# Moving VectorE's split of a gated weight piece ahead of the softmax reciprocal in the odd attention heads

## What was changed

In the odd heads VectorE's split of the gated piece (the second one of the head before, plus two) goes from behind the reciprocal to between the head's maximum and its reciprocal. Nothing else is changed; which engine splits which piece stays as it was, so that the call does something in heads 1, 3 and 5 (pieces 3, 6 and 9 of the gated ones) and nothing in head 7, whose piece is GpSimd's.

```diff
 
             for u in range(AH):
                 maxima(u)
+                if u % 2:
+                    lo_w(N_GATED + GATED_AT[u - 1][-1] + AHEAD)
                 inverse(u)
                 if u == 1:
                     low_s(0)
                 if u % 2:
-                    lo_w(N_GATED + GATED_AT[u - 1][-1] + AHEAD)
                     if u >= 3:
                         gated((u - 3) // 2)
                 elif u:
```

## The computation

```python
def gqa_block_attention(q, k_all, v_all):      # 8 query heads, 2 key heads, 1280 keys
    s = jnp.einsum('bqgrd,bkgd->bgrqk', qi, k_all).astype(jnp.float32) * scale
    p = jax.nn.softmax(s, axis=-1)
    return jnp.einsum('bgrqk,bkgd->bqgrd', p.astype(v_all.dtype), v_all)
...
y_ret = retention_branch(ret_q, kx, vx, ret_g, log_gamma, ctx_states)
y_att = gqa_block_attention(qxa, k_all, v_all) * jax.nn.silu(att_g)
y = jax.nn.sigmoid(mg_ret) * (y_ret @ w_o_ret) + jax.nn.sigmoid(mg_att) * (y_att @ w_o_att)
out = y @ w_out
x_new = x + gate[:, None] * out
```

## Baseline

| | before |
|---|---|
| median of 3 runs | 491.53 us (488.55 to 493.65) |
| the profiled execution, time | 490.2 us |
| its span on the slowest core (7) | 488.0 us (all cores 479.2 to 488.0) |
| TensorE busy | 443.5 us, 91% |
| VectorE busy | 255.6 us, 52% |
| ScalarE busy | 278.3 us, 57% |
| GpSimd busy | 186.8 us, 38% |
| the chain that ended last | PE 56%, DMA 15%, DVE 9%, ACT 9%, issue 5%, POOL 4% |

### One profiled run, no edit

One profiled execution on the slowest core, in us unless ns is written; L12 is line 12 of the kernel. 1 busy time (PEld: TensorE's weight loads), 2 busy tenths in 40 slices (PEclk: granted clock), 3 DMA queues, 4 the chain that ended last, 5 costly groups with the idle time before them and its releaser, 6 DMA issues.

```text
span 488.0 us, 5106 instructions; the slowest of 8 cores (479.2 to 488.0 us)
## 1 busy us (share of the span) xinstructions
PE 443.5 (91%) x1972; PEld 339.3 (70%) x1972; DVE 255.6 (52%) x270; ACT 278.3 (57%) x380; POOL 186.8 (38%) x107
## 2 busy tenths in 40 slices
PE   2987998989999999999686999999899999998696
PEld 0111566767888888888475888887788888786475
DVE  0245536552345334145886277547583244576965
ACT  2894776652434341238677768739936553666830
POOL 0005110043665474000815565607977591413000
PEclk9998599899999999999979999999999999999899
DMA  7999269642432421288946444657555476799741
GB/s 227 297 322 338 86 213 308 215 190 73 154 116 86 148 101 66 106 258 285 269 192 226 172 143 146 230 132 266 162 179 210 152 279 257 236 310 342 279 171 44
DMA packets 22644, 97.39 MB, mean 200 GB/s; under 512 B 2646, under 2 KB 6616, under 8 KB 13658
## 3 DMA queue, kind: packets, MB, share of 16 engines
q1 hardware_dynamic: 21600, 96.42, 58.8%
q10 hardware_dynamic: 1020, 0.64, 0.6%
HBM read 88.67 MB, written 8.39 MB: 199 GB/s over the span
## 4 chain that ended last, share of the span: by engine, by line
PE 56%; DMA 15%; DVE 9%; ACT 9%; issue 5%; POOL 4%; SPq 1%; POOLq 0%; ACTq 0%; DVEq 0%
PE ps L1342 39%; PE ps L1610 9%; DMA w_raw<-stream_dram 8%; DVE w_lo L983 6%; DMA ada<-ada_dram 5%; ACT w_hi L631 4%; PE ps L1354 3%; PE ps L1385 3%; DMA hn_raw<-h_rows 2%; PE ps L1376 2%; ACT soft L853 1%; POOL w_lo L556 1%; POOL xh L562 1%; DVE ada_rows L1040 1%; POOL hn_lo L618 1%
## 5 line engine op out<-in xcount | busy, mean ns | idle before, releaser
L631 ACT CAST w_hi<-w_raw 128x2048 fp32r<-128x2048 f32 x62 | 118.1, 1913 | 38.5 <-DMA w_raw<-stream_dram 38.3
L983 DVE TENSOR_TENSOR w_lo<-w_raw,w_hi 128x2048 fp32r<-128x2048 f32 x43 | 114.8, 2687 | 33.4 <-ACT w_hi L631 33.2
L556 POOL TENSOR_TENSOR w_lo<-w_raw,w_hi 128x2048 fp32r<-128x2048 f32 x19 | 90.2, 4750 | 107.8 <-ACT w_hi L631 107.8
L1342 PE MATMUL ps<-w_hi,own_hi 128*128 128x512 f32 x120 | 50.5, 421 | 5.8 <-DVE w_lo L983 4.5
L1342 PE MATMUL ps<-w_lo,own_hi 128*128 128x512 f32 x120 | 48.6, 405 | 0.0
L1342 PE MATMUL ps<-w_hi,own_lo 128*128 128x512 f32 x120 | 48.3, 403 | 0.0
L618 POOL TENSOR_TENSOR hn_lo<-hn_raw,hn_hi 128x512 fp32r<-128x512 f32 x20 | 33.9, 1716 | 24.8 <-ACT hn_hi L912 24.8
L1385 PE MATMUL ps<-ada,vec_cols 128*2 128x512 f32 x64 | 30.8, 640 | 10.7 <-DMA ada<-ada_dram 10.6
L562 POOL TENSOR_TENSOR xh<-xh,mod_rows 128x1024 f32<-128x1024 f32 x9 | 21.5, 2386 | 48.2 <-DVE xh L1023 48.2
L1342 PEld LDWEIGHTS ps<-w_hi,own_hi 128*128 128x128 f32 x120 | 23.8, 198 | 14.5 <-DVE w_lo L983 5.8
L1610 PE MATMUL ps<-p_hi,hn_hi 128*128 128x512 f32 x80 | 31.3, 391 | 0.3 <-DVE p_lo L1250 0.3
(11 more groups left out here) (217 smaller groups left out, 944.5 us busy)
## 6 DMA issues: line engine op xcount, KB each, us to landing
w_raw<-stream_dram SPq DMA_DIRECT2D x62, 1024.0 KB, 7.5
ada<-ada_dram SPq DMA_DIRECT2D x8, 1024.0 KB, 20.9
xh<-tokens_dram SPq DMA_DIRECT2D x10, 512.0 KB, 3.9
h_rows<-xh SPq DMA_DIRECT2D x10, 512.0 KB, 2.6
hn_raw<-h_rows SPq DMA_DIRECT2D x20, 256.0 KB, 3.7
kv_rows<-kvst SPq DMA_DIRECT2D x10, 256.0 KB, 2.1
k_raw<-kv_rows SPq DMA_DIRECT2D x1, 1280.0 KB, 8.1
v_raw<-kv_rows SPq DMA_DIRECT2D x1, 1280.0 KB, 11.6
```

Of the source, the lines that this page charges most:

```text
L556: pool.tensor_tensor(w[SLOT[n]][1][:], w_raw(n), w[SLOT[n]][0][:].bitcast(F32), ALU.subtract).then_inc(w_lo_pool, 1)
L631: act.copy(w[SLOT[n]][0][:], w_raw(n)).then_inc(w_hi, 1)
L983: dve.tensor_tensor(w[SLOT[n]][1][:], w_raw(n), w[SLOT[n]][0][:].bitcast(F32), ALU.subtract).then_inc(w_lo_dve, 1)
L1342: ins = pe.matmul(out, stat[a], mov[b], start=start and k == 0 and i == 0, stop=stop and k == len(terms) - 1 and i == 2)
```

## On the chip

New time over old: 0.9894, so faster.

The changed kernel takes 486.78 us (median of 8 runs, 484.91 to 488.04) against 491.6 us before (8 runs, 488.55 to 493.65): a ratio of 0.9894 with a 95% interval of 0.9869 to 0.9920. On a second occasion it was 485.40 us against 492.38 us, a ratio of 0.9867 (0.9837 to 0.9897). The forecast was 486.5 us. In some executions of the experiments the cores of one die ran at a lower clock; ratios leave those out, and rows are taken from cores at the usual clock.

What follows compares the result with a forecast made beforehand. The prediction took TensorE to bound the attention stage. From 491.6 us before, 5.1 us saved in head 1 and at most half a microsecond in heads 3 and 5 gave 486.5 us, range 482.5 to 490.5 us.

Steps and rivals of the forecast that it cites:

- The step on head 1: Head 1's split before the reciprocal: w_lo ready near 261.7 us, TensorE runs on without the 3.51 us wait, 5.1 us saved.
- The step on GpSimd's order: Heads 3 and 5: VectorE starts 0.5 to 0.9 us before GpSimd, so its 5.41 us splits become about 2.3 us.
- The step on heads 3 and 5: Shorter VectorE splits in heads 3 and 5, where TensorE hardly waits (0.40 us at 304.5 us): at most half a microsecond.
- The way to the other side: GpSimd first in heads 3 and 5: reciprocals 3.5 us late, transposes delayed, 495 us; slower by over 1%: chance 0.05.

## Review

### Why the prediction was right, and where a step of it was not

**The main cause.** TensorE had a hole of 3.5 us in head 2, on seven of eight cores (2.8 us on the other), because the low part of its next weight piece was split too late on VectorE, behind GpSimd's split, whose end it had to wait for; and after the hole it ran the first seven of twelve matmuls at the lower clock. The change moved that split of head 1 into the 1.5 to 2.8 us in which VectorE waited for ScalarE's exponents. The time between the transposes of heads 0 and 1 fell from 14.29 to 8.71 us in the mean of the cores. With head 1 alone moved it was 8.32 to 9.39 us on the cores at the usual clock, and the kernel took 0.988 (0.9814 to 0.9946) of the time before. With heads 3 and 5 alone moved it took 0.9989 (0.9954 to 1.0023).

**The step on head 1: 5.1 us saved.** The forecast was that w_lo would be there near 261.7 us, the reciprocal hardly delayed, and TensorE would run on with twelve matmuls at 0.227 us. The trace of after shows the reciprocal at 261.74 us, TensorE without a wait, and 5.40 us saved on core 7, 5.6 us in the mean. Of this 3.67 us were the gap in front of head 2's first gated matmul (3.79 us from the start of the last matmul of the scores before, 0.12 us after), and 0.18 us lay ahead of that. The other 1.55 us came almost wholly from the clock: the twelve matmuls took 4.31 us from their first start to the transposes before (267.26 to 271.57 us), the first seven of them at the lower of TensorE's two levels (1.2 GHz, 0.43 us from start to start, 0.59 us behind the very first), and 2.76 us after (263.60 to 266.36 us), all at the upper level (2.4 GHz, 0.23 us). The granted clock of the stretch between the transposes rose from 0.88 to 1.00. The forecast also had GpSimd's split come out 1 us later without harm. On core 2, where its end can be read by itself, it ended at 261.96 us, 8.59 us behind the transposes of head 0 instead of 7.95 us, and TensorE began with the next gated piece, behind the transposes, at 262.98 us.

**The step on GpSimd's order.** The forecast took a split alone as 2.27 us and one inside GpSimd's as 5.41 us, and said that the change makes VectorE first. The runs confirm this as a wait for the end of the other's instruction, and they correct one reading: the forecast put the late split of head 1 down to its place behind the reciprocal and the low part of head 0. In truth the end of GpSimd's split set when it was done: GpSimd's ran on to 265.06 us on core 7, and VectorE's ended 2.15 us after that, at 267.21 us, though a split of 2.28 us begun at 264.25 us would by itself have ended near 266.5 us (an estimate). Before, in head 3 of core 7, GpSimd's split ran from 279.51 to 284.12 us, VectorE's started at 280.86 us and ended at 286.27 us, 2.15 us after GpSimd's end. With the split of head 1 moved only ahead of the low part of head 0, still behind the reciprocal, it began 1.35 us after GpSimd's, took 5.38 us, and TensorE waited 3.49 us as before. So the place in front of the reciprocal counts because it is in front of GpSimd's start, not because the queue behind it is shorter. The Trainium skill, page "SBUF — State Buffer", section "Who interferes with whom", says that a VectorE instruction with two SBUF inputs contends with a GpSimd instruction that reads SBUF, and that the second to issue is blocked until the first is done. With that rule the traces agree: 2.28 us for VectorE's split where it was first, 5.37 to 6.68 us where it was second and GpSimd's had begun 0.07 to 1.37 us before.

**The step on heads 3 and 5: at most half a microsecond.** This term was mis-sized. It was read from the waits that the timeline names (0.40 us at 304.5 us), and the stretch from the transposes of head 1 to those of head 7 shrank by 1.16 us on core 7 and 1.3 us in the mean. The missing part lies mostly around and below the waits of that listing: in head 4 TensorE's first gated matmul began 0.28 us after the last one of the scores instead of 0.12 us, and was itself 0.47 us long instead of 0.40 us; in head 6 the gap was 0.68 us instead of 0.12 us, so that 0.26 and 0.66 us were gained from the transposes of head 2 to those of head 3 and from head 4 to head 5; and the last transposes came 0.24 us earlier still. That last part differs by up to 0.6 us between the cores of the kernel before and need not be an effect of the change. With heads 3 and 5 alone moved the stretch was 48.50 us in the mean of the cores against 49.63 us.

**The sum.** The forecast added 5.1 us for head 1 and at most 0.5 us for heads 3 and 5, against 4.8 us measured on one occasion and 7.0 us on the other. In the stage itself 6.9 us were saved in the mean of the cores, and the mean span fell by 5.5 us: in that one execution TensorE reached the transposes of head 0 1.6 us later than before, at 256.3 us against 254.7 us in the mean, and nothing of the saving was lost behind the stage. On core 5, the slowest, ScalarE waited 1.30 us for a weight load ahead of it, against 0.45 us before, and TensorE 0.77 us for the low part of that piece. In the profiled execution of the second occasion the changed kernel reached the transposes of head 0 at 254.8 us, saved the same 6.9 us in the stage, and its mean span was 477.4 us, 6.9 us less than before. So the delay ahead of the stage does not come with the change every time, and it can account for a good part of the difference between 4.8 and 7.0 us; what sets it from one execution to the next was not tested.

**The way to the other side.** The forecast named a loss, 495 us, if GpSimd got in first in heads 3 and 5. With VectorE's splits in these two heads made to wait for the end of GpSimd's, the kernel took 495.35 us in a single comparable time. That the number agrees is luck. The forecast had the reciprocals come 3.5 us late; in this run those of heads 3 and 5 came some 5.2 us later on core 0, measured from the transposes of the head before, than in the changed kernel. And four cores, the slowest among them, also lost the order in head 1, where 11.4 to 13.8 us instead of 8.3 to 8.8 us lay between the transposes of heads 0 and 1. The path was another too: the forecast named the transposes, and the largest wait was TensorE's 3.1 to 3.5 us for a PSUM bank, whose copy stood in ScalarE's queue behind the scaling that needed the reciprocal. In the changed kernel it does not happen, since VectorE starts 0.6 us ahead of GpSimd in both heads.

### What to carry to other kernels

Look for the stretch in which the bounding engine is not busy, and ask what the engine that it waits for was doing before: here VectorE stood idle for a short wait in front of a tiny instruction, and a long one that fits in that wait cost nothing there. Where VectorE and GpSimd both subtract from SBUF, read off which of the two starts first, since the second pays the whole remainder of the first; an earlier place in the queue is worth nothing if the start still falls inside the other's instruction. Before moving work in front of a step that another engine waits for, look at everything behind it in that engine's queue, PSUM copies that free banks included.

### What the runs showed of the hardware

I had not expected how sharp the order between the two engines is. In head 1 of the changed kernel, core 1, GpSimd's split is recorded at 259.09 us and VectorE's at 259.10 us, and VectorE was served (2.28 us), so that at 0.01 us the record does not tell which came first. In the run in which VectorE was made to wait for GpSimd in heads 3 and 5, GpSimd's start in head 1 was recorded 0.08 us ahead on one core, and VectorE's split took 6.67 us. With one start about a tenth of a microsecond the other way a core's stage changes by 3 to 5 us, though this cost the kernel nothing that the median shows: held in order by a wait it took 485.64 us, unheld 485.40 us.
